# A decoder step on one core: the value tile of the new tokens in two passes, and four other steps placed sooner

### What is the reference?

```python
xn = rms_norm(x, norm_mix_g)
z = xn @ w_in                       # q, k, v (8 heads x 64) and conv h, B, C (512 each)
q, k, v, hc, gb, gc = split(z)
attn_o = merge_of_three_dilated_windows(q, k, v)   # new tokens also read the cached k and v
u = gc * hc
conv_o = gb * short_conv(u, w_conv)                # width 3
h = x + concat(attn_o, conv_o) @ w_out
hn = rms_norm(h, norm_ffn_g)
y = h + (silu(hn @ w_gate) * (hn @ w_up)) @ w_down  # D_FF = 2816
y = rms_norm(y, norm_final_g)
# also returned: the new rows of k and v, and the last conv inputs
```

### What was edited?

The value tile of the 32 new tokens gets a stationary operand of 64 columns, 32 of the high and 32 of the low part of the activations, copied side by side by ScalarE beforehand. It is multiplied with the high and then with the low part of the weights, so the tile has two passes (and one product more than before, low x low). The two groups of 32 rows that come out are added: ScalarE copies the second group to SBUF, VectorE adds the first. The second convolution job, which reuses that PSUM bank, waits for the sum.

Four steps get another place. ScalarE's high part of the first gate weights moves ahead of the squares of the output jobs 27 and 28. Two of its copies of product 7 (tiles 1 and 2) move ahead of activation and weight casts. SyncE issues the store of the second hidden half ahead of a weight load.

```diff
+        x_own = pair_lo[:, 1, 0:2 * SAMP * KT].rearrange("p (k t) -> p k t", k=KT)
+        v_low = early[0:SAMP, 0, 1, 0:512]
...
                 store_hidden(0, f - 1)
+                store_hidden(1, f - 1)
                 if f < FT - 1:
                     load_gate(2 * f + 3)
-                store_hidden(1, f - 1)
...
+            def own_values():
+
+                pe.wait_ge(own_copied, 2)
+                for k in range(KT):
+                    u, wc = k // 2, slice(512 * (k % 2), 512 * (k % 2) + 512)
+                    pe.matmul(ps[0:2 * SAMP, OWN_BANK, :], x_own[:, k, :], v_hi[u][:, wc], start=(k == 0), stop=False)
+                    mm = pe.matmul(ps[0:2 * SAMP, OWN_BANK, :], x_own[:, k, :], v_lo[u][:, wc], start=False, stop=(k == KT - 1))
+                mm.then_inc(job_done, 2)
+
-            for tt in range(VT):
-                m = P if tt < VT - 1 else SAMP
+            for tt in range(VT - 1):
...
+            pe.wait_ge(val_copied, 2 * (VT - 7) + 2)
+            own_values()
...
-                    pe.wait_ge(val_copied, 2 * tt + 2)
+                    if tt == VT - 1:
+                        pe.wait_ge(v_summed, 1)
+                    else:
+                        pe.wait_ge(val_copied, 2 * tt + 2)
...
+            act.wait_ge(raw_hi, KT)
+            copy(x_own[:, :, 0:SAMP], act_hi[:, :, PROMPT:TOK]).then_inc(own_copied, 1)
+            act.wait_ge(raw_lo, KT)
+            copy(x_own[:, :, SAMP:2 * SAMP], act_lo[:, :, PROMPT:TOK]).then_inc(own_copied, 1)
...
+                if j == QK_JOBS + V_JOBS - 2:
+                    act.wait_ge(job_done, QK_JOBS + V_JOBS)
+                    copy(v_low, ps[SAMP:2 * SAMP, OWN_BANK, :]).then_inc(v_moved, 1)
+                    act.wait_ge(v_summed, 1)
...
                 if tt == VT - 1:
+                    src = v_low[:, 256 * vb:256 * vb + 256]
                     act.activation(v_s[:, 256 * vb:256 * vb + 256], src, ACT.Copy, scale=r).then_inc(v_kept, 1)
...
+            weight_high(0, "G")
             for j in range(ROWS_BEHIND + 2, OUT_JOBS - 2):
                 square(j)
-                if j == OUT_JOBS - 4:
-                    weight_high(0, "G")
...
-            for k in range(4):
+            for k in range(2):
+                combo_high(S2, y11, k, S2_AT[k])
+            keep_p7(1)
+            for k in range(2, 4):
                 combo_high(S2, y11, k, S2_AT[k])
             act.wait_ge(gate_done, GATE_NO[0, "U2"])
-            for k in range(2):
-                combo_high(S1, y21, k, S1_AT[k])
-            keep_p7(1)
-            for k in range(2, 4):
+            for k in range(4):
                 combo_high(S1, y21, k, S1_AT[k])
...
                 silu_first(f)
+                if f == 2:
+                    keep_p7(f)
                 weight_high(f + 1, "P1")
                 if f > 2:
                     keep_u2(f)
                 weight_high(f + 1, "P2")
-                keep_p7(f)
+                if f > 2:
+                    keep_p7(f)
...
+                if j == QK_JOBS + V_JOBS - 2:
+                    dve.wait_ge(v_moved, 1)
+                    dve.tensor_tensor(v_low, ps[0:SAMP, OWN_BANK, :], v_low, ALU.add).then_inc(v_summed, 1)
```

More of the change, by code:

```diff
@@ L278, in build @@
         h_sq = sem("h_sq")
+        own_copied, v_moved, v_summed = sem("own_copied"), sem("v_moved"), sem("v_summed")
         half_hi, half_root = sem("half_hi"), sem("half_root")
@@ L959, in sample_channels @@
                 mm.then_inc(s_chan, 1)
-            for tt in range(VT):
-                m = P if tt < VT - 1 else SAMP
-                tk = slice(P * tt, P * tt + m)
+            def own_values():
[6 more added lines that the diff above has]
+            for tt in range(VT - 1):
+                tk = slice(P * tt, P * tt + P)
                 if tt < 6:
@@ L973, in _ @@
                     wc = slice(512 * (k % 2), 512 * (k % 2) + 512)
-                    out = ps[0:m, IN_BANK + tt % 6, :]
+                    out = ps[:, IN_BANK + tt % 6, :]
                     pe.matmul(out, act_hi[:, k, tk], v_hi[u][:, wc], start=(k == 0), stop=False)
@@ L2460 @@
 IN_BANK = 2
+OWN_BANK = IN_BANK + (VT - 1) % 6
 STEPS = 4 * KT
```

### What did one profiled run look like?

The page is one execution under the profiler, slowest core; times in us unless marked ns, Lnnn a source line. Parts: engine busy times, 40 slices in busy tenths (PEclk is TensorE's granted clock), DMA queues, the critical chain, the costliest instruction groups (busy, mean ns, idle before and its releaser), DMA issues.

```text
span 1245.2 us, 22505 instructions
## 1 busy us (share of the span) xinstructions
PE 1224.3 (98%) x9232; PEld 1133.4 (91%) x9232; DVE 580.4 (47%) x982; ACT 419.9 (34%) x807; POOL 495.8 (40%) x414
## 2 busy tenths in 40 slices
PE   7999999999999999999999999999999999999998
PEld 6998777888855589999999999999999999999997
DVE  6854313315566533379534333322111169756665
ACT  6000110010377731245433333333333344335452
POOL 3454023234043133041687777776867650000000
PEclk9999999999999999999999999999999999999999
DMA  5455466444221042011444645554131396223223
GB/s 209 167 185 184 145 221 251 139 141 147 68 69 68 1 158 86 1 35 35 145 128 162 199 161 205 162 184 124 66 100 55 114 355 239 94 86 102 77 78 105
DMA packets 59989, 163.55 MB, mean 131 GB/s; under 512 B 6448, under 2 KB 19952, under 8 KB 55664
## 3 DMA queue, kind: packets, MB, share of 16 engines
q1 hardware_dynamic: 59888, 162.12, 38.0%
HBM read 127.81 MB, written 34.28 MB: 130 GB/s over the span
## 4 chain that ended last, share of the span: by engine, by line
PE 90%; DVE 3%; POOL 2%; issue 2%; ACT 1%; DMA 1%; SPq 0%; DVEq 0%; POOLq 0%; ACTq 0%
PE ps L1288 11%; PE ps L1290 11%; PE ps L1289 10%; PE ps L1314 6%; PE ps L1315 6%; PE ps L1316 6%; PE ps L858 6%; PE ps L860 6%; PE ps L859 6%; PE ps L998 3%; PE ps L1041 3%; PE ps L1065 2%; PE ps L1066 2%; PE ps L1067 2%; PE ps L1020 2%
## 5 line engine op out<-in xcount | busy, mean ns | idle before, releaser
L1288 PE MATMUL ps<-combo,w_hi 128*128 128x264 f32 x672 | 191.1, 284 | 0.9 <-ACT evac L1387 0.9
L1290 PE MATMUL ps<-combo,w_lo 128*128 128x264 f32 x672 | 190.8, 284 | 0.0
L1289 PE MATMUL ps<-combo,w_hi 128*128 128x264 f32 x672 | 190.5, 283 | 0.0
L858 PE MATMUL ps<-act_hi,w_hi 128*128 128x352 f32 x480 | 158.7, 331 | 8.2 <-DVE act_lo L1838 8.2
L859 PE MATMUL ps<-act_lo,w_hi 128*128 128x352 f32 x480 | 154.8, 322 | 0.0
L860 PE MATMUL ps<-act_hi,w_lo 128*128 128x352 f32 x480 | 154.8, 322 | 0.0
L1314 PE MATMUL ps<-hid,w_hi 128*128 128x264 f32 x536 | 152.7, 285 | 0.0
L1315 PE MATMUL ps<-hid,w_hi 128*128 128x264 f32 x536 | 152.4, 284 | 0.0
L1316 PE MATMUL ps<-hid,w_lo 128*128 128x264 f32 x536 | 152.3, 284 | 0.0
L776 POOL TENSOR_TENSOR w_lo<-w_stage,w_hi 128x512 fp32r<-128x512 f32 (+1 forms) x71 | 98.4, 1386 | 124.7 <-ACT w_hi L1387 124.5
L1288 PEld LDWEIGHTS ps<-combo,w_hi 128*128 128x128 f32 x672 | 126.3, 188 | 1.1 <-issue 1.1
(11 more groups left out here) (394 smaller groups left out, 2955.2 us busy)
## 6 DMA issues: line engine op xcount, KB each, us to landing
w_stage<-in_w SPq DMA_DIRECT2D x61, 512.0 KB, 4.2
resid<-in_state_k SPq DMA_DIRECT2D x8, 1792.0 KB, 7.4
v_buf<-in_state_v SPq DMA_DIRECT2D x14, 1024.0 KB, 5.1
h_d<-evac SPq DMA_DIRECT2D x44, 264.0 KB, 2.6
norms<-in_w SPq DMA_DIRECT2D x22, 512.0 KB, 4.3
t_d<-norms SPq DMA_DIRECT2D x11, 1024.0 KB, 7.7
resid<-in_xT SPq DMA_DIRECT2D x16, 528.0 KB, 8.1
raw<-in_w SPq DMA_DIRECT2D x14, 512.0 KB, 4.2
```

The source lines that it names most:

```text
L858: pe.matmul(out, hi, rhs_hi, start=first, stop=False)
L1288: pe.matmul(out, hi[:, wk], x_hi[:, k, tk], start=(k == 0 and first), stop=False, skip_group_check=not first)
L1289: pe.matmul(out, hi[:, wk], x_lo[:, k, tk], start=False, stop=False, skip_group_check=not first)
L1290: mm = pe.matmul(out, lo[:, wk], x_hi[:, k, tk], start=False, stop=(k == 3), skip_group_check=not first)
```

### How long did it take before?

| | before |
|---|---|
| time, median of 3 | 1246.76 us |
| profiled execution's own time | 1246.96 us |
| span of its profile | 1245.2 us |
| granted TensorE clock | 0.998 |
| busy: TensorE matmul | 1224.3 us (98%) |
| busy: VectorE, ScalarE, GpSimd | 580.4, 419.9, 495.8 us |
| chain that ended last | 90% TensorE, 3% VectorE, 2% GpSimd, 1% ScalarE, 1% DMA |

### What happened to the run time?

The kernel now needs 0.54% less time.

The kernel after the change takes 1240.17 us (median of 6 runs, 1239.68 to 1240.40), the kernel before 1246.74 us in runs beside it. The ratio is 0.9946 with a 95% interval of 0.9936 to 0.9957: 6.6 us are gone.

The account below looks back on a forecast made before the run. TensorE, busy for 1224.3 of 1245.2 us, was taken as the bound. Savings of 1.85 + 1.1 + 3.4 = 6.35 us, less about 0.5 given back, gave 1240.9 us, 0.5% faster, range 1239.8 to 1243.4 us.

Parts of the forecast that it names:

- the four waits: Start of the SwiGLU stage: TensorE's waits of 1.1 us for the first gate's low part and 3.4 us for evacuation copies go.
- Eight matmuls of 0.231 us make 1.85 us: Value tile of the 32 new tokens: 16 matmuls in place of 24, 0.231 us apart, saving 1.85 us.
- The new link of copy and sum is off TensorE's path: Value tile: the link takes some 1.3 us; TensorE needs nothing from it before the second convolution job, about 3.8 us later.
- The earlier gate cast covers the 1.1 us: SwiGLU start: the gate cast, put before the squares, runs about 2.5 us earlier, covering TensorE's 1.1 us wait.
- The earlier copies of product 7 take away 1.6 and 0.8 us: SwiGLU start: product 7's copies at 587.07 and 611.43, moved ahead of casts, remove waits of 1.6 and 0.8 us.
- The store ahead of the load ends the last 0.9 us: The copy at 630.05 waited 4.04 us for a store behind a weight load; issued first, it should end 0.9 us.
- About 0.5 us is given back, to the transpose and to VectorE: About 0.5 us of the gain lost to the new tokens' first transpose and VectorE chains that TensorE reaches earlier.
- The strongest way to the other side: First three SwiGLU tiles: TensorE waits for GpSimd, losing the 4.5 us; late weight loads add a microsecond or two: 1247 us.

### Why was the prediction right, and which of its terms was mis-sized?

The kernel became 6.6 us faster because TensorE, busy for 98% of the span, got eight matmuls less and lost four waits at the start of the SwiGLU stage. The value tile of the new tokens takes 3.72 us instead of 5.55, which is 1.8 us. The waits were 1.1 us for the low part of the first gate weights, and 1.6, 0.8 and 0.9 us for three copies out of PSUM; from start to start of the matmuls around them they cost 5.1 us together. After the change one wait of 0.3 us is left in that stage, which costs 0.45. The time forecast was 1240.9 us, the time measured 1240.17. The mechanism was as forecast; the term that was mis-sized is the four waits, put at 4.5 us.

Step by step:

- *Eight matmuls of 0.231 us make 1.85 us.* Right: the tile shrank by 1.83 us in the trace, and with the three passes put back alone the time rose by 1.64 us.
- *The new link of copy and sum is off TensorE's path.* Right: it ran from 162.48 to 163.78 us, beside the first convolution job.
- *The earlier gate cast covers the 1.1 us.* Right: with the cast put back alone a wait of 1.0 us came back, and the time rose to 1241.86 us.
- *The earlier copies of product 7 take away 1.6 and 0.8 us.* Right: with both put back alone waits of 2.4 us came back and the time rose by 2.4 us, to 1242.55.
- *The store ahead of the load ends the last 0.9 us.* Right for the kernel before, where moved alone it gave 1.3 us. It isn't a term that can be added to the others, though. With the store alone put back behind the weight load the time was 1244.86 us, so the other three parts together gave 1.9 us (3.4 by the three shortest of its ten times, which fit executions in which the clock stayed up), where each of them put back alone had cost 1.6, 1.7 and 2.4 us, 5.7 in all. The reason is who sets the pace, as GpSimd's row in that kernel shows:

```profile
618.66 1.33 POOL L813 TENSOR_TENSOR evac<-evac 128x528 f32<-128x528 f32 x1
```

With the other parts TensorE can start product P5 of tile 3 (a half-size product of the third SwiGLU tile after the first) some 5.4 us sooner (624.29 us instead of 629.7, which is the start of 630.80 less what its wait cost). GpSimd, busy for 9.9 of the 10 us from 610 on, comes to the second hidden half of tile 2 only 3.9 us sooner (618.66 instead of 622.57 us), and its store behind the load lands only 3.5 us sooner (4.3 us after 622.15 instead of 4.4 after 625.56). So the wait grows by 1.9, from 0.9 to 2.8 us; the product starts 3.0 us late, and the granted clock then was at half for some 3.4 us, which cost another 1.6. The store first was what let the other parts count.
- *About 0.5 us is given back, to the transpose and to VectorE.* A guess whose size came out right: the transpose found its data ready with 0.24 us to spare, and one wait for VectorE cost 0.45 us (0.3 idle).
- *The sum takes the four waits at 1.1 + 3.4 = 4.5 us, the idle time that the profile lists.* Too small by 0.56 us, most of the 0.7 that the forecast was off. These rows of the kernel before show why:

```profile
585.89 0.28 PE L1290 MATMUL ps<-combo,w_lo 128*128 128x264 f32 x1
587.81 0.36 PE L1288 MATMUL ps<-combo_b,w_hi 128*128 128x264 f32 x1 [1.64 <-ACT evac L1387]
```

The matmul at 585.89 us should have been followed by one 0.12 us later, as matmuls of this size are elsewhere; it was followed by one at 587.81, so 1.80 us were lost where the row says 1.64 idle. A matmul's row lasts 0.28 us while matmuls start 0.12 us apart, and the 0.16 us between are lost once at every wait. Reckoned so from start to start, the four waits cost 1.21, 1.80, 0.97 and 1.08 us, 5.06 in all. The Trainium skill states in "TensorE: Matmul & The Clock Gate", section "Step-by-step: what each phase is for", that the drain of one matmul overlaps the fill of the next when the next is already queued. That fits these rows, in which a wait costs 0.16 us more than its idle time.
- *The strongest way to the other side: GpSimd becomes what TensorE waits for, and weight loads go out late.* It did not happen in the kernel as changed, though its mechanism is there: ScalarE's copy, which needs the buffer that GpSimd's product and its store free, ended 0.3 us before TensorE came to P5 of tile 3. The loads behind the stores cost nothing that shows.

The later landing has a cause that the runs show. The store (264 KB) and the load (512 KB) are issued by the same engine. Issued just behind the load the store landed in 4.3 us. Issued just ahead of it, after the same wait for GpSimd, it landed in 2.2 us, and TensorE's wait went from 2.8 to 0.3 us. The Trainium skill states in "DMA: Bandwidth & Descriptors", section "Queues, rings and completion order", that each DMA engine takes up the descriptors of a ring in their order; the two landings agree with that.

With the whole change the same store took 3.3 us, though no load went out for 1.7 us after it. The DMA view of that stretch (620.0 to 622.5 us) shows what else moved, a load of instructions (packets, MB, share of the DMA engines):

```profile
q8 instruction: 1, 0.02, 2.4%
h_d<-evac SPq DMA_DIRECT2D x1, 264.0 KB, 3.3
```

By the trace's records that packet of 16 KB ran from 620.82 to 621.78 us, and of the store's 16 landing signals 15 were there by 622.08 us and one came at 623.31. With the gate cast put back the same happened (packet 0.8 us after the store's issue, landing 3.2 us), and with the store moved alone in the kernel before it took 2.6 us (packet 0.1 us after the issue); with the value tile in three passes, or with the copies of product 7 put back, the packet came 1.5 us ahead of the issue or 1.7 us behind it, and the store landed in 2.1 us. So undisturbed the store takes some 2.1 us, and the instruction load fits as what held one of its 16 parts; no run moved that load, so the cause is argued from these traces and not shown by a change. It would also be why ScalarE's copy was ready only 0.3 us ahead of TensorE.

### What carries over to other kernels?

Waits that are listed side by side aren't a sum: take away the early ones, and ask at the next one whether the engine behind it comes earlier by as much. Here three of four changes together were worth 1.9 us without the fourth and 5.2 us with it, though the fourth was worth 1.3 us alone. The price of a wait is read from the starts of the matmuls around it, not from the idle time alone: here it was 0.16 us more each time. A small store that frees a buffer on the critical path belongs ahead of a large load in the same queue, not only ahead of the load's wait.

### What did the runs show of the hardware?

- A wait of 2.8 us on TensorE in the midst of dense work was followed by a stretch of some 3.4 us at a granted clock of 0.50, the lower of its two levels (1.2 of 2.4 GHz), in which matmuls of 264 columns started 0.22 us apart instead of 0.12; waits of 1.6, 1.1 and 0.9 us in the other traces were not followed by a lower clock. One trace shows the first.
- A stationary operand of 64 columns cost the same per matmul of 512 columns as one of 32: 0.233 against 0.231 us from start to start.
- A store of 264 KB landed in 2.1 to 2.2 us by itself, in 4.3 to 4.4 us when it was issued 0.4 us behind a load of 512 KB by the same engine, and in 2.6 to 3.3 us in three executions in which a 16 KB load of instructions began within 0.9 us of its issue.
